# Eight experts rewritten to bf16 in place of ten, and no rewriting during the merge stage

**Profile.** How to read it: one execution, slowest core, us unless ns; L and a number is a source line. 1 busy time by engine, 2 the same in 40 slices (tenths; PEclk the granted TensorE clock), 3 DMA queues, 4 the chain that set the end, 5 groups by cost and what they waited for, 6 DMA issues and landing times.

```text
span 2206.0 us, 42302 instructions; the slowest of 8 cores (2176.1 to 2206.0 us)
## 1 busy us (share of the span) xinstructions
PE 1976.9 (90%) x14169; PEld 1085.9 (49%) x14169; DVE 986.6 (45%) x1679; ACT 1001.9 (45%) x1742; POOL 616.4 (28%) x706
## 2 busy tenths in 40 slices
PE   6999999999999978777768879559999999999997
PEld 5964444476444545443445546434444444444443
DVE  4558995530000466777745556563232223222210
ACT  5567778843333566876334334312232222322222
POOL 4446662111110101121434433203222131323221
PEclk9999999999999797888989889769999999999999
DMA  9969889997998886899899897656779989899994
GB/s 227 241 106 134 130 127 141 140 148 144 173 158 143 169 206 155 116 174 144 133 218 222 206 227 190 193 103 186 199 189 194 277 140 233 203 210 197 229 175 71
DMA packets 168225, 384.48 MB, mean 174 GB/s; under 512 B 14928, under 2 KB 58064, under 8 KB 157520
## 3 DMA queue, kind: packets, MB, share of 16 engines
q0 software_dynamic: 85856, 170.66, 53.0%
q1 hardware_dynamic: 69776, 198.53, 32.3%
q10 hardware_dynamic: 12384, 12.58, 2.2%
HBM read 401.36 MB, written 163.58 MB: 256 GB/s over the span
## 4 chain that ended last, share of the span: by engine, by line
PE 72%; DVE 8%; DMA 7%; issue 6%; ACT 4%; POOL 2%; DVEq 0%; ACTq 0%; POOLq 0%; SPq 0%
PE ps_psA L494 18%; PE ps_psG L1829 10%; PE ps_psG L1835 10%; PE ps_psG L1849 10%; DMA sb_sg<-sgT 6%; PE ps_psA L490 6%; PE ps_psX L1434 3%; PE ps_yd L903 2%; PE ps_sps L872 2%; POOL sb_t L705 1%; PE ps_psE L1451 1%; DVE sb_stg L679 1%; PE ps_tpG L1797 1%; PE ps_yb L1112 1%; PE ps_msps L587 1%
## 5 line engine op out<-in xcount | busy, mean ns | idle before, releaser
L494 PE MATMUL ps_psA<-sb_hT,sb_wbf 128*128 128x512 bf16 x2304 | 523.3, 379 | 0.0
L494 PEld LDWEIGHTS ps_psA<-sb_hT,sb_wbf 128*128 128x128 bf16 x2304 | 225.0, 98 | 260.6
L1922 DVE TENSOR_TENSOR sb_actT<-sb_sa,ps_psG 128x512 bf16<-128x512 f32 x128 | 88.0, 688 | 467.5 <-PE ps_psG L1835 464.7
L1829 PE MATMUL ps_psG<-sb_xinT,sb_wgu 128*128 128x512 bf16 x1024 | 243.5, 381 | 1.1 <-DVE sb_xinT L1898 1.1
L1835 PE MATMUL ps_psG<-sb_xinT,sb_wgu 128*128 128x512 bf16 x1024 | 242.3, 379 | 0.0
L1849 PE MATMUL ps_psG<-sb_wdn,sb_actT 128*128 128x512 bf16 x1024 | 223.8, 379 | 1.2 <-DVE sb_actT L1922 1.2
L1875 ACT ACTIVATE sb_sa<-ps_psG 128x512 f32<-128x512 f32 x128 | 76.4, 597 | 317.2 <-PE ps_psG L1829 317.2
L1763 POOL DMA_INDIRECT out<-sb_yst,sb_idx_all x64 | 101.4, 1585 | 286.1 <-ACT sb_yst L1887 229.6
L1327 POOL TENSOR_TENSOR sb_mT<-sb_m,sb_m 128x256 bf16<-128x256 f32 x128 | 116.7, 917 | 158.4 <-DVE sb_m L1382 157.9
L1835 PEld LDWEIGHTS ps_psG<-sb_xinT,sb_wgu 128*128 128x128 bf16 x1024 | 100.5, 98 | 121.3 <-issue 1.1
L1829 PEld LDWEIGHTS ps_psG<-sb_xinT,sb_wgu 128*128 128x128 bf16 x1024 | 99.4, 98 | 119.5 <-issue 3.0
(11 more groups left out here) (164 smaller groups left out, 3054.0 us busy)
## 6 DMA issues: line engine op xcount, KB each, us to landing
sb_wgu<-wcv SPq DMA_DIRECT2D x40, 1024.0 KB, 13.9
sb_xt<-x SPq DMA_DIRECT2D x64, 512.0 KB, 8.7
wcv<-w_gate POOLq DMA_DIRECT2D x80, 256.0 KB, 10.9
wcv<-w_up POOLq DMA_DIRECT2D x80, 256.0 KB, 11.5
qkT<-sb_stg SPq DMA_DIRECT2D x80, 256.0 KB, 8.8
wcv<-w_down POOLq DMA_DIRECT2D x80, 256.0 KB, 8.4
sb_wdn<-wcv SPq DMA_DIRECT2D x20, 1024.0 KB, 15.8
sgT<-sb_stg SPq DMA_DIRECT2D x64, 256.0 KB, 10.4
```

The lines of the kernel that those rows point to most:

```text
L494: ins = e.matmul(ps[:], lhsT=wb_[:, c, j * 128:(j + 1) * 128], rhs=hT[:, c, tb * 512:(tb + 1) * 512], start=(c == 0), stop=(c == 7))
L1829: ins = e.matmul(pa[:], lhsT=wgu[2 * k_][:, c, fsl], rhs=xT[:, c, :], start=(c == 0), stop=(c == 7))
```

**Starting point.**

- time, median of 3: 2211.07 us (2205.15 to 2245.54)
- the profiled execution: 2207.66 us; span of its slowest core 2206.0 us (cores 2176.1 to 2206.0)
- PE / DVE / ACT / POOL busy: 1976.9 / 986.6 / 1001.9 / 616.4 us
- E, 1060 to 1180 us: PE busy 92.25 us, clock 0.91, DMA share 0.88
- E, 1180 to 1250 us: PE busy 51.64 us, clock 0.85, DMA share 0.88
- E, 1250 to 1310 us: PE busy 46.64 us, clock 0.89, DMA share 0.99
- pieces of the chain in E that are the load of `sg`: 46.60 us from 1091.86, 48.92 us from 1172.22, 44.20 us from 1255.93
- G, after 1400 us: software queue (f32 weights, gathers, scatters) 88.09 MB, 62.6% of 16 engines; load of 1024 KB of `w_gate` 23.4 us, `w_up` 29.6 us, `w_down` 41.6 us to landing

**Computes.**

```python
h = rms_norm(x); proj = h @ W_in                     # qa ka va qn kn vn ga gn, 5888 columns
y_a = dilated_window_attention(qa, ka, va) @ w_dil_branch
y_b = neighbourhood_attention(qn, kn, vn) @ w_na_branch
merged = sigmoid(ga) * y_a + sigmoid(gn) * y_b       # "the merge"
x = x + merged @ w_out
h2 = rms_norm(x)
# 16 experts, each takes its 512 best tokens of the 4096 (D = FF = 1024):
aff = softmax(h2 @ w_router); gates, idx = top_k(aff.T, 512)
xin = h2[idx]
y = (silu(xin @ w_gate[e]) * (xin @ w_up[e])) @ w_down[e]
x[idx] += y * gates
```

**Change tried.** The list of rewritten experts has eight entries instead of ten, f32 and rewritten ones in turn except for 7 and 8, and E issues no rewriting DMAs. The order of experts 0 to 15 is the same. 192 rewriting DMAs are left, issued at the same pace by the stages ahead of E. G loads experts 0, 2, 4, 6, 9, 11, 13, 15 as f32 (before: 0, 5, 8, 11, 13, 15).

```diff
-PRE = [1, 2, 3, 4, 6, 7, 9, 10, 12, 14]
+PRE = [1, 3, 5, 7, 8, 10, 12, 14]
@@ E_pool
                     e.tensor_tensor(out=mT[tb % 2][:, ob, hf * 256:(hf + 1) * 256], in0=m1[q % 2][:], in1=m2[q % 2][:],
                                     op=ALU.add).then_inc(e_mT, 1)
-                    if q % 3 == 0:
-                        convert_next(e, 1)
```

**Effect.** Faster: a run takes 1.3% less time than it did.

| | before | after |
|---|---|---|
| time, median | 2208.23 us (2205.15 to 2245.54, 4 runs) | 2178.19 us (2174.80 to 2182.74, 4 runs) |
| ratio to before | | 0.987, 95% interval 0.9839 to 0.9901 |
| span of the slowest core in the profile | 2206.0 us (core 0) | 2174.5 us (core 1) |

The change makes the kernel about 29 us, 1.3%, faster: less than the 2% that was held likeliest, inside the range. An execution in which the four cores of one group ran some per cent longer at a lower granted clock, or which took over 1.5% more than the fastest of its kernel (here the one of 2245.54 us), is in the medians and not in the ratios.

A forecast was written before the change was run, and what follows sets the result against it. The prediction took the merge to be bound by gate loads slowed by full DMA engines, not by TensorE. From 2211 us it took 49 for waits and 4 for the clock, added 3 for the experts: 2161 us, range 2140 to 2192.

The forecast's parts named there:

- The gates' loads: In the merge: without the rewriting, the three waits for the gates go nearly whole, 45 to 52 us on the path.
- The scaling: In the merge: a 46 us gate load, scaled by the DMA total falling from 83% to about 53%, takes about 31 us.
- The clock, 3 to 8 us: In the merge: the clock, 0.85 to 0.91, recovers where TensorE no longer pauses, gaining 3 to 8 us.
- the sum: Whole kernel: 2211 - 49 - 4 + 3 = 2161 us, from the merge's waits, the clock and the expert stage.
- The expert stage, 0 to 5 us: In the expert stage: two more f32 experts, some 12.6 MB more, cost 0 to 5 us for an occasional late load.
- The strongest way to the other side: Expert stage: five or six f32 experts start 15 to 20 us late, costing 90 us against 50 gained, about 2255 us.

**Why the prediction was right in direction and range, and 17 us too low.**

The main cause of the outcome: without the rewriting DMAs the merge no longer waits for its gates, which is worth 54.6 us by itself; the expert stage takes 29.2 us of it back, mostly because the f32 weights of expert 2, not rewritten any more, are issued too late. Both numbers are timings of kernels with one part of the change each. With expert 2's first loads issued ahead of its gathers, and nothing else changed, the kernel took 0.9785 of before in place of 0.987, which is some 19 of the 29.2 us. The change whole made 2178.19 us of 2208.23.

**The gates' loads were slowed by the rewriting, and 45 to 52 us would come back: right.** The prediction expected a load to fall from 46 us to about 31 us or less, the time of a block (one eighth of the merge), since the software queue with its rewriting held 29.9% of the 16 engines' time. The median load went from 35.1 us (core 0) to 18.3 us (core 1; 15.9 on core 0), well under the 29 us that a block takes in the changed kernel, and the waits are gone: TensorE's idle time in the merge fell from 64.0 to 15.6 us on core 0, by 48.4 us. The scaling had a slip that changed nothing (46 us by 53.4 and 83.3% is 29.5 us, not 31), and the total that it went by, 53%, is not what the engines then showed: what was left to move went through in a shorter merge, at a DMA share of 0.63 in place of 0.85. The Trainium skill, DMA: Bandwidth & Descriptors, section Queues, rings and completion order, says that each DMA engine takes turns between the queues that have work for it; the trace agrees as far as it goes: a load on ScalarE's queue became shorter, 15.9 in place of 35.1 us on core 0, when the rewriting on GpSimd's queue was gone. In what order the engines served the queues it doesn't show.

**The clock, 3 to 8 us: right.** TensorE paused less, its granted clock in the merge rose from 0.92 to 0.99, and the same 2103 multiplications took 7.0 us less of busy time on core 0, where the sum had 4.

**The expert stage, 0 to 5 us: wrong, and the step that failed.** The argument was that a late stretch of the old kernel, where f32 and rewritten experts alternate, ran at a DMA share of 1.03 to 1.04 with TensorE busy 49.20 of 50 us, so alternation would be free everywhere. (It isn't quite everywhere: experts 7 and 8 both come rewritten.) Free it is in the changed kernel too from expert 7 on. It isn't at the start. On the slowest core the span from expert 1 to expert 15 grew from 626.9 to 658.1 us:

- 20 us of it lie between experts 1 and 2. Later in the stage GpSimd has the indices of expert `x + 2` early, so its weights are issued as soon as their buffers are free (those of expert 4 at 1555.83 us, 2 us before expert 2's down projection). For expert 2 the indices come at 1460 us, and the loads wait behind the gathers in GpSimd's program, to 1468.77 us. With the loads put ahead of the gathers they were issued 2 us before expert 0's down projection, which in the changed kernel would be 1445 us: they are some 23 us late. Then weights, scatter and gathers come at once, at a mean busy share of the 16 DMA engines that goes from 0.08 to 0.87 and 1.03, and TensorE waits 17.9 us and then runs 2 us longer at a granted clock of 0.74. In the kernel with the early loads, at equal bytes, all eight cores made this step in 44.99 us, and the kernel took 2158.69 us, 0.9785 of before (the changed kernel 0.987).
- What TensorE waits for there is only a matter of order: with the scatter put ahead of the weights the 17.9 us wait for the scatter (core 1) became a wait of 24.6 us for the weights (core 0), and the time stayed at 0.989 of before.
- The other 11 us (0 to 12 us with the early loads, by core) are small waits from expert 3 to 7, where f32 experts 2, 4 and 6 come in turn with rewritten ones and gathers land late. With expert 2 rewritten and seven f32 experts alternating after it, such waits showed late instead, 9 us on the slowest core. With the scatter of expert 0 put ahead they were gone, with the same list, on a TensorE that had already lost 26 to 29 us. So the list alone doesn't make them. That the software queue builds a backlog, and drains it where TensorE is held up or where two rewritten experts stand together (7 and 8), fits all three, but was only argued: their cause stays open.

**The strongest way to the other side, a software queue that falls behind, so that five or six f32 experts start 15 to 20 us late:** near to what happened, but priced far too high, and with another cause for its largest part. On the slowest core one expert came 20 us late, because its loads were issued late, and four by 0.5 to 5 us. (Its price, 90 us against 50 gained, makes 2251 us, not 2255.)

**The sum.** Predicted were -49 and -4 us for the merge and +3 for the experts; measured by the parts alone, -54.6 and +29.2. The merge was forecast within 2 us. The expert term was 26 us too small, and that decided between 2% and 1.3%. That the forecast missed by only 17 us is in part luck: both parts together gained about 29 us where the two alone make 25.4, a gap inside their intervals, and the kernel before took 2208 us where the sum began at 2211. With the early loads the kernel stands at 0.9785 of before (0.9750 to 0.9819), and without added f32 experts at 0.9753 (0.9732 to 0.9773): issued in time they cost some 7 us, near the 0 to 5 us of the forecast, though the intervals overlap.

**What to carry to other kernels.**

When load is moved from one stage to another, read the stage that receives it at its start as well as in its steady part: a share of 1.03 without waits shows that the traffic can be carried, not that it is issued in time. Look in the issuing engine's timeline for what stands ahead of each load in program order, and for stretches before it where the DMA engines are idle. Traffic that nobody waits for (a copy for later) can be what a load on another queue waits for, and taking it away there may be worth more than what it saves later: here 54.6 us against 29.2.

**What was not expected of the hardware.**

- With the DMA engines at a share of 0.85 in the merge, a 2048 KB load took 35.1 us in the median and up to 49 us, though its own packets need about 8 us (13.6% of 360 us for six loads); at 0.63, with the same GB/s, it took 15.9 us (core 0 in both).
- Swapping two sets of DMAs on a full software queue moved a wait of 17.9 us for one of them to a wait of 24.6 us for the other and left the time unchanged (0.9888 of before, where the changed kernel has 0.987).
- Four f32-to-bf16 loads of 1024 KB each, issued together with scatters and gathers around them, needed 56 us until the last had landed in the first experts. Over the old expert stage, where such loads are issued by fours too, the median of one was 23.4 us (`w_gate`) and 29.6 us (`w_up`).
